# Building fourteen of the sixteen token lists of an expert layer beside the expert products

**Trace summary.** The page is one execution under the profiler, slowest core; times in us unless marked ns, Lnnn a source line. Parts: engine busy times, 40 slices in busy tenths (PEclk is TensorE's granted clock), DMA queues, the critical chain, the costliest instruction groups (busy, mean ns, idle before and its releaser), DMA issues.

```text
span 1551.6 us, 28263 instructions
## 1 busy us (share of the span) xinstructions
PE 1360.3 (88%) x10889; PEld 765.2 (49%) x10890; DVE 606.3 (39%) x1542; ACT 305.6 (20%) x777; POOL 124.9 (8%) x374
## 2 busy tenths in 40 slices
PE   7999998899689999998599987888999599998990
PEld 4454454454555555554543433455646365555550
DVE  2169733251513111110547997666303422111115
ACT  2121133321100000001303112455601000000102
POOL 1010190001000000000200000000000100000002
PEclk9999989899789999999599998899999699999995
DMA  8523567761658999998301021332443479999975
GB/s 266 200 52 119 187 200 229 226 264 41 249 196 323 360 391 398 399 402 341 128 5 55 31 109 55 110 108 73 131 175 120 156 304 344 394 387 388 396 289 194
DMA packets 87385, 341.04 MB, mean 220 GB/s; under 512 B 25671, under 2 KB 32935, under 8 KB 73286
## 3 DMA queue, kind: packets, MB, share of 16 engines
q1 hardware_dynamic: 67246, 289.40, 50.8%
q0 software_dynamic: 10656, 37.56, 7.1%
q10 hardware_dynamic: 9344, 12.20, 2.3%
HBM read 309.00 MB, written 30.47 MB: 219 GB/s over the span
## 4 chain that ended last, share of the span: by engine, by line
PE 63%; DVE 14%; DMA 12%; SPq 4%; issue 4%; ACT 2%; POOL 1%; POOLq 0%; ACTq 0%; DVEq 0%
PE banks L1161 19%; DMA arena<-in_wstream 9%; PE banks L840 9%; PE banks L1189 8%; PE banks L1067 6%; DVE arena L1746 4%; PE banks L868 3%; SPq L458 2%; PE banks L818 2%; PE banks L987 2%; DVE arena L1874 2%; DVE arena L1868 2%; PE banks L798 1%; DVE arena L1896 1%; DVE arena L1893 1%
## 5 line engine op out<-in xcount | busy, mean ns | idle before, releaser
L1161 PE MATMUL banks<-arena 128*32 128x128 f32 (+1 forms) x4736 | 363.3, 337 | 25.5 <-DMA arena<-in_wstream 13.1
L1161 PEld LDWEIGHTS banks<-arena 128*32 128x32 f32 (+1 forms) x4736 | 242.7, 127 | 145.3 <-issue 52.7
L1189 PE MATMUL banks<-arena 128*64 128x512 f32 (+1 forms) x1184 | 173.3, 492 | 1.1 <-ACT arena L1641 1.1
L1746 DVE TENSOR_TENSOR arena<-arena,banks 128x256 f32<-128x256 f32 (+5 forms) x84 | 38.5, 459 | 278.5 <-PE banks L1161 181.2
L840 PE MATMUL banks<-arena 128*128 128x512 f32 x320 | 144.0, 605 | 0.5 <-DMA arena<-in_wstream 0.5
L2118 DVE COPY arena<-banks 128x256 f32<-128x256 f32 (+1 forms) x56 | 21.4, 382 | 295.6 <-PE banks L1174 289.3
L1746 DVE TENSOR_TENSOR arena<-banks,arena 128x512 f32<-128x512 f32 (+5 forms) x159 | 70.7, 474 | 137.0 <-ACT arena L1565 81.3
L1067 PE MATMUL banks<-arena 128*128 128x512 f32 x256 | 115.4, 609 | 3.6 <-ACT arena L1681 2.3
L868 PE MATMUL banks<-arena 128*128 128x512 f32 x256 | 118.1, 606 | 0.0
L1641 ACT ACTIVATE arena<-banks 128x512 f32<-128x512 f32 (+1 forms) x56 | 29.6, 529 | 369.3 <-PE banks L1189 369.3
L1189 PEld LDWEIGHTS banks<-arena 128*64 128x64 f32 (+1 forms) x1184 | 59.6, 123 | 83.7 <-issue 68.3
(11 more groups left out here) (278 smaller groups left out, 1419.0 us busy)
## 6 DMA issues: line engine op xcount, KB each, us to landing
arena<-in_wstream SPq DMA_DIRECT2D x109, 2048.0 KB, 13.2
arena<-in_fox_kt SPq DMA_DIRECT2D x64, 256.0 KB, 3.1
arena<-in_fox_v SPq DMA_DIRECT2D x64, 256.0 KB, 3.0
arena<-in_dsa_page SPq DMA_DIRECT2D x64, 256.0 KB, 3.1
expert_rows<-arena ACTq DMA_DIRECT2D x76, 128.0 KB, 9.1
expert_rows<-arena POOLq DMA_DIRECT2D x1, 6656.0 KB, 19.4
hn_scratch<-arena POOLq DMA_DIRECT2D x8, 512.0 KB, 2.9
expert_rows<-arena ACTq DMA_DIRECT2D x68, 32.0 KB, 8.2
```

The costliest lines, as they stand in the source:

```text
L1161: last = mm(bank(b, 0, 4 * n, n * j, n * j + n), x[:, c, :], w[:, c, 4 * n * j:4 * n * j + 4 * n], start=(c == 0), stop=(c == DC - 1))
L1189: last = mm(bank(3, 0, 8 * n, n * q, n * q + n), ht2[g % 2][:, 128 * i + n * j:128 * i + n * j + n], w[:, c, 8 * n * q:8 * n * q + 8 * n], ...
L1746: return v.tensor_tensor(out, x, y, op)
```

**Old kernel.**

- time, median of 3 runs: 1546.62 us (1541.4 to 1553.47)
- the profiled execution: its time, its span: 1553.47 us, 1551.6 us
- TensorE matmul (PE) busy: 1360.3 us, 88%
- VectorE (DVE) busy: 606.3 us, 39%
- ScalarE (ACT) busy: 305.6 us, 20%
- GpSimd (POOL) busy: 124.9 us, 8%
- chain that ended last: PE 63%, DVE 14%, DMA 12%
- gate and up products (L1161): 363.3 us in 4736 matmuls
- down products (L1189): 173.3 us in 1184 matmuls

**Task.**

```python
def hier_moe(h, w_group, b_group, w_router, b_router, w_gate, w_up, w_down):
    ...
    g_w, g_idx = lax.top_k(jax.nn.softmax(g_logits, axis=-1), 1)
    ...
    e_in = e_logits[jnp.arange(m), g_idx[:, 0]]
    top_v, top_i = lax.top_k(e_in, TOP_K_INNER)
    top_w = jax.nn.softmax(top_v, axis=-1) * g_w
    expert_id = g_idx * E_PER_GROUP + top_i
    combine = jnp.einsum('mk,mke->me', top_w, jax.nn.one_hot(expert_id, N_EXPERTS, dtype=jnp.float32))
    y = jnp.zeros((m, d), jnp.float32)
    for e in range(N_EXPERTS):
        hid = jax.nn.silu(x2 @ w_gate[e]) * (x2 @ w_up[e])
        y = y + combine[:, e:e + 1] * (hid @ w_down[e]).astype(jnp.float32)
    return y.astype(h.dtype).reshape(n, t, d)
```

**Modification.** The lists of experts 0 and 1 are built first, from the places of all tokens (`posm`, -1 where a token is not the expert's). The one-hot matrices of the other fourteen experts are built tile by tile (`dmat`) behind the first two groups of the expert products; their matmuls, with one column of token numbers each, stand behind the down product of group 0 (tile 0) and the up product of group 2 (tiles 1 to 4). `list_order` moves from ahead of the expert products to group 2. The declarations of the buffers are left out here.

```diff
@@ -1121,15 +1120,23 @@
                 last = mm(bank(2, 0, NE), ones16, mask16[:, s, :], start=(s == 0), stop=(s == NT - 1))
             last.then_inc(S(f"pos_mm{l}"), 1)
 
-            pe.wait_ge(S(f"placed{l}"), upto(f"placed{l}", 1))
-            for n in range(2 * NT):
-                last = mm(bank(5, 0, NE), slot_of[:, n, :], tok_of[:, n, :], start=(n == 0), stop=(n == 2 * NT - 1))
-            last.then_inc(S(f"list_mm{l}"), 1)
-            pe.wait_ge(S(f"extra{l}"), upto(f"extra{l}", 1))
-            for n in range(2 * NT):
-                last = mm(bank(2, 16, 16 + NE, 0, 32), slot_x[:, n, :], tok_of[:, n, :], start=(n == 0),
-                          stop=(n == 2 * NT - 1))
-            last.then_inc(S(f"extra_mm{l}"), 1)
+            pe.wait_ge(S(f"early{l}"), upto(f"early{l}", 1))
+            for e in range(2):
+                for t in range(NT):
+                    last = mm(bank(5, 16 + e, 17 + e), d_early[:, t, e, :], tokid16[:, t:t + 1], start=(t == 0),
+                              stop=(t == NT - 1))
+            last.then_inc(S(f"early_mm{l}"), 1)
+
+        def lists(l, t):
+
+            pe.wait_ge(S(f"dmat{l}"), upto(f"dmat{l}", t + 1))
+            for e in range(NE - 2):
+                last = mm(bank(5, e, e + 1), dmat[t][:, e, :], tokid16[:, t:t + 1], start=(t == 0 and e == 0),
+                          stop=(t == NT - 1), skip_group_check=True)
+            last = mm(bank(5, NE, NE + 1, 0, 32), d_extra[:, t, :], tokid16[:, t:t + 1], start=False,
+                      stop=(t == NT - 1), skip_group_check=True)
+            if t == NT - 1:
+                last.then_inc(S(f"tok_mm{l}"), 1)
 
         def turn_x(l, s):
             par, n = s % 2, min(32 * UNITS[s], 128)
@@ -1204,15 +1211,18 @@
                     turn_hid(g - 1)
                 if off == 0:
                     landed(s, 1)
-                if g == 1:
-                    pe.wait_ge(S(f"tok{l}"), upto(f"tok{l}", 2))
                 if g > 1:
                     pe.wait_ge(S(f"ht_ev{l}"), upto(f"ht_ev{l}", g - 1))
                 part_features(1 + g % 2, g3(slots[l][s % 2][1], DC), x, n).then_inc(S(f"up_mm{l}"), 1)
+                if g == 2:
+                    for t in range(1, NT):
+                        lists(l, t)
                 if g == ENDS[s] - 1 and s + 1 < NE:
                     turn_x(l, s + 1)
                 if g > 0:
                     down(g - 1)
+                if g == 1:
+                    lists(l, 0)
             turn_hid(GROUPS - 1)
             down(GROUPS - 1)
 
@@ -2007,38 +2017,43 @@
             tt(wts[:, NT:2 * NT], wts[:, 0:NT], sm[4][:, 0:NT], ALU.mult).then_inc(S("dve_chain"), 1)
             dve.wait_ge(S("dve_chain"), chained())
 
-            tt(tok_of.rearrange("p (k t) e -> p k t e", k=2), oh_both.rearrange("p k (t e) -> p k t e", t=NT),
-               tokid16[:, 0:NT].unsqueeze(1).unsqueeze(3).broadcast_to([128, 2, NT, NE]), ALU.mult)
             dve.wait_ge(S(f"pos_mm{l}"), upto(f"pos_mm{l}", 1))
             step(v.tensor_copy(pos, g3(bank(1, 0, NT * NE), NT)))
             v.tensor_copy(cnt, bank(2, 0, NE))
-            some = rt_buf(416, 2 * NT * NE)
-            step(tt(g3(some, 2), oh_both, bc_mid(at("A3", 2456, NT * NE), 2), ALU.mult))
-            step(v.tensor_reduce(pos_of, some.rearrange("p (n e) -> p n e", e=NE), X, ALU.add))
-            tt(slot_of, bc_mid(slot16, 2 * NT), bc_last(pos_of, 128), ALU.is_equal).then_inc(S(f"placed{l}"), 1)
-            step(v.tensor_scalar(pos_x, pos_of, -float(CAP), None, ALU.add))
-            tt(slot_x, bc_mid(slot16[:, 0:32], 2 * NT), bc_last(pos_x, 32), ALU.is_equal).then_inc(S(f"extra{l}"), 1)
+            step(v.scalar_tensor_tensor(out=posm, in0=pos, scalar=1.0, in1=mask16, op0=ALU.add, op1=ALU.mult))
+            step(v.tensor_scalar(posm, posm, -1.0, None, ALU.add))
+            tt(d_early, slot16.unsqueeze(1).unsqueeze(1).broadcast_to([128, NT, 2, 128]), bc_last(posm[:, :, 0:2], 128),
+               ALU.is_equal).then_inc(S(f"early{l}"), 1)
             step(v.scalar_tensor_tensor(out=key, in0=cnt, scalar=16.0, in1=kofs, op0=ALU.mult, op1=ALU.add))
             step(tt(g3(square, NE), bc_mid(key, NE), bc_last(key, NE), ALU.is_gt))
             step(v.tensor_reduce(rank, g3(square, NE), X, ALU.add))
-            dve.wait_ge(S(f"list_mm{l}"), upto(f"list_mm{l}", 1))
-            v.tensor_copy(tok_f, bank(5, 0, NE))
-            v.tensor_copy(tok_u[:, 0:2], bank(5, 0, 2)).then_inc(S(f"tok{l}"), 1)
+            dve.wait_ge(S(f"early_mm{l}"), upto(f"early_mm{l}", 1))
+            v.tensor_copy(tok_u[:, 0:2], bank(5, 16, 18)).then_inc(S(f"tok{l}"), 1)
             step(tt(chosen, bc_mid(rank, NE), bc_last(rho, NE), ALU.is_equal))
             step(tt(g3(square, NE), chosen, bc_mid(blocks, NE), ALU.mult))
             step(v.tensor_reduce(block_f, g3(square, NE), X, ALU.add))
             v.tensor_copy(block_i, block_f[0:1, :]).then_inc(S(f"ranked{l}"), 1)
 
+        def first_lists(l):
+
+            step(tt(g3(square[:, 0:NT * NE], NT), posm, bc_mid(chosen[:, 2, :], NT), ALU.mult))
+            step(v.tensor_reduce(pos_x, g3(square[:, 0:NT * NE], NT), X, ALU.add))
+            step(v.tensor_scalar(pos_x, pos_x, -float(CAP), None, ALU.add))
+            tt(d_extra, bc_mid(slot16[:, 0:32], NT), bc_last(pos_x, 32), ALU.is_equal)
+
+        def list_places(l, t):
+
+            tt(dmat[t], bc_mid(slot16, NE - 2), bc_last(posm[:, t, 2:NE], 128), ALU.is_equal)\
+                .then_inc(S(f"dmat{l}"), 1)
+
         def list_order(l):
 
             some = square[:, 0:(NE - 2) ** 2].rearrange("p (s e) -> p s e", e=NE - 2)
-            step(tt(some, chosen[:, 2:NE, 2:NE], bc_mid(tok_f[:, 2:NE], NE - 2), ALU.mult))
-            v.tensor_reduce(tok_s, some, X, ALU.add)
-            dve.wait_ge(S(f"extra_mm{l}"), upto(f"extra_mm{l}", 1))
-            step(tt(tok_f[0:32, :], chosen[0:32, 2, :], bank(2, 16, 16 + NE, 0, 32), ALU.mult))
-            step(v.tensor_reduce(pos_x[0:32, 0:1], tok_f[0:32, :], X, ALU.add))
-            v.tensor_copy(tok_u[0:32, NE:NE + 1], pos_x[0:32, 0:1])
-            v.tensor_copy(tok_u[:, 2:NE], tok_s).then_inc(S(f"tok{l}"), 1)
+            dve.wait_ge(S(f"tok_mm{l}"), upto(f"tok_mm{l}", 1))
+            step(tt(some, chosen[:, 2:NE, 2:NE], bc_mid(bank(5, 0, NE - 2), NE - 2), ALU.mult))
+            step(v.tensor_reduce(tok_f[:, 0:NE - 2], some, X, ALU.add))
+            v.tensor_copy(tok_u[:, 2:NE], tok_f[:, 0:NE - 2])
+            v.tensor_copy(tok_u[0:32, NE:NE + 1], bank(5, NE, NE + 1, 0, 32)).then_inc(S(f"tok{l}"), 1)
 
         def row_bases(l):
 
@@ -2117,7 +2132,6 @@
                 n = 4 * PARTS[g][2]
                 v.tensor_copy(ht2[g % 2][:, 0:n], bank(1 + g % 2, 256, 256 + n)).then_inc(S(f"ht_ev{l}"), 1)
 
-            list_order(l)
             inputs(0)
             for g, (s, off, n) in enumerate(PARTS):
                 if g > 0:
@@ -2128,6 +2142,16 @@
                     .then_inc(S(f"hid{l}"), 1)
                 if g == ENDS[s] - 1 and s + 1 < NE:
                     inputs(s + 1)
+                if g == 0:
+                    first_lists(l)
+                    dve.wait_ge(S(f"hn_out{l}_0"), upto(f"hn_out{l}_0", 48))
+                    dve.wait_ge(S(f"hn_out{l}_1"), upto(f"hn_out{l}_1", 32))
+                    list_places(l, 0)
+                if g == 1:
+                    for t in range(1, NT):
+                        list_places(l, t)
+                if g == 2:
+                    list_order(l)
                 if g == 4:
                     row_bases(l)
                     row_keys(l)
```

More of the change, by code:

```diff
@@ L109 @@
     (10, "out_mm out_add"),
-    (NT, "hn hn_t xt sq ms root combined"),
-    (1, "route_mm mask pos_mm placed extra list_mm ranked tables extra_mm turns row_u qbd"),
+    (NT, "hn hn_t xt sq ms root combined dmat"),
+    (1, "route_mm mask pos_mm early early_mm ranked tables tok_mm turns row_u qbd"),
     (2, "tail_mm tail_ev route_dve route_act tok"),
@@ L273, in trunk @@
     tail_t = at("QT", 0, TOK)
[L274 to L277, removed]
+    dmat = [g3(x.bitcast(F16), NE - 2) for x in [at("WORK", 1024 * i, 896) for i in range(4)] + [at("A3", 720, 896)]]
+    d_early = at("A3", 0, 640).bitcast(F16).rearrange("p (t e s) -> p t e s", t=NT, e=2)
+    d_extra = g3(at("A3", 640, 80).bitcast(F16), NT)
     rho, caps, bases, kofs, blocks = [at("A3", 1616 + 16 * i, NE) for i in range(5)]
@@ L285, in trunk @@
     block_i = at("A3", 2352, NE, 0, 1).bitcast(I32)
+    pos_x = at("A3", 2368, NT)
     cnt = at("A3", 2424, NE)
@@ L289, in trunk @@
     delta = at("A3", 2536, NE)
-    tok_s = at("A3", 900, NE - 2)
     places = [g3(at("WORK", 2048 + 320 * i, 320).bitcast(F16), NT) for i in range(2)]
@@ L316, in trunk @@
     wts = rt_buf(166, 2 * NT)
-    oh_both = g3(rt_buf(256, 160), 2)
+    posm = g3(rt_buf(176, 80), NT)
     oh = [g3(rt_buf(256 + 80 * i, 80), NT) for i in range(2)]
```

**Effect.** The edit cost 0.9% of the run time.

| | before | after |
|---|---|---|
| time, median of 6 runs each | 1546.81 us (1541.4 to 1553.47) | 1559.4 us (1553.99 to 1566.49) |
| ratio after to before | | 1.009, 95% interval 1.0068 to 1.0111 |
| VectorE busy | 606.3 us | 624.3 us |

A forecast was written before the change was run, and what follows sets the result against it. The prediction took the matmul engine to bound both expert stages. Per layer -1 + 2.3 + 5.3 + 2 = +8.6 us, +17 us for two layers; it forecast 1563 us, range 1548 to 1574.

The forecast's parts named there:

- TensorE bounds the start of the expert stage: Both expert stages: matmul records between 448 and 530 us follow almost without a gap, so delays there reach the end.
- The first gather comes 1 us earlier per layer: Way to the first gather: the 320-element build, small vector operations and a copy leave the chain, about -1 us per layer.
- Five late builds on VectorE cost nothing: Lists of the other fourteen experts: five 1792-element builds, about 2.1 us each, fit into vector-engine gaps at no cost.
- 75 list matmuls cost 2.3 us: One-column matmuls on the full matmul engine: likely +2.3 us per layer, at most 3.2 us.
- TensorE waits 5.3 us for the third gather: After the last list matmul: 9.9 us landing plus 1.5 us vector work and issue, less 6.1 us of products, per layer.
- The wait lowers the clock by 2 us: Matmul engine after the third gather's wait: a lower clock adds about 2 us per layer, as after a 3.58 us gap.
- The rival that the prediction named: Third gather lands in its shortest 4.2 us: no wait or clock loss, +1.3 us per layer, 1549 us; no separate chance.
- The terms were added: Sum per layer of first gather, list matmuls, gather wait and clock: -1 + 2.3 + 5.3 + 2 = +8.6 us.

The follow-up runs named there:

- the interleaved kernel: The changed kernel with the 60 list matmuls of tiles 1 to 4 placed four at a time between group 2's up matmuls; 1591.97 us, ratio 1.0292.

**Why the total came near and where the steps went wrong.**

The prediction was 1563 us, +16 us; measured were 1559.4 us, +12.6 us with an interval of 1.0068 to 1.0111. It gave "slower by over 1%" a chance of 0.52 and "within 1%" 0.45; the measured 0.9% is the second.

The main cause of the measured slowdown is the late list matmuls on TensorE, 15 behind the down product of group 0 and 60 in a row behind the up product of group 2. They lengthen the stretch from the down product of group 0 to that of group 2 twice: by their own time, 2.7 us per layer, and by the half clock that follows them, 1.7 us per layer. With the third expert's gather taken early and these matmuls kept, that stretch was 4.4 us longer than before the change in each layer, and the kernel 7.4 us slower (1553.29 against 1545.92 us). With the matmuls and the late gather both gone, the stretch was 18.40 us, as before the change. The late gather, issued only after the last list matmul, adds the remaining 2.4 and 2.2 us of the 6.8 and 6.6 us by which the change lengthened the stretch. This is the split when the gather is taken early first. With the matmuls taken out and the gather left late, the stretch was longer still, 29.7 and 30.4 us against 25.2 and 25.0 us: the late gather is a delay of its own, which the matmuls largely cover.

- **TensorE bounds the start of the expert stage.** Right. What was added there between two products came out at the end: 6.81 + 6.58 us of longer stretch, and 12.6 us of time.
- **The first gather comes 1 us earlier per layer.** The issue did, by 1.12 and 1.14 us, but only layer 1 kept it (1.15 us). In layer 0 the transposes began 0.16 us later than before. There a weight load issued ahead of the gather was still in flight, and in all seven kernels traced the transposes started 0.3 to 1.6 us after that load landed; that the load is the cause was not tried by itself.
- **Five late builds on VectorE cost nothing.** Right in the stretch: with the builds kept and the list matmuls and the late gather removed, it matched that of the kernel before to 0.01 us, though VectorE was busy 18 us more in the changed kernel.
- **75 list matmuls cost 2.3 us.** They cost 2.7 us: 0.64 us behind the down product of group 0 and 2.08 us behind the up product of group 2.
- **TensorE waits 5.3 us for the third gather.** This step failed, on both sides of its sum. The wait for the gather itself was zero, and that for its extra rows, a second small gather behind it, 1.07 and 0.77 us. The landing was taken as the median of all gathers, 9.9 us; this gather landed within 7.3 us. And the products that TensorE runs in the meantime were put at 6.1 us; they took 5.87 us before (461.46 to 467.33), but 8.77 us now (460.90 to 469.67), slowed by the half clock and by gaps. Landing times are not one population. In the changed kernel the next weight load was issued 1.53 us behind the gather. With the list matmuls removed and the gather left late, the weight load came 0.42 us behind it, the transposes started only 13.06 us after the gather's issue, and TensorE did wait, 4.50 us and 1.03 us. The Trainium skill's "Trainium Kernel Development and Optimization", Key Constraints, says that transfers issued from the SyncE, ScalarE and GpSimd queues all run on the same 16 DMA engines and interleave; the two landing times agree with that, though the lead was not changed by itself.
- **The wait lowers the clock by 2 us.** The size was near, 1.7 us, but not the reason. The clock fell from 1.00 to 0.50, the lower of its two levels (1.2 of 2.4 GHz), directly behind the list matmuls, with TensorE busy throughout and the gather not yet waited for. It fell alike with the gather early. With the same matmuls spread among the up matmuls it stayed at 1.00. The Trainium skill's "TensorE: Matmul & The Clock Gate", Part 1, describes a clock gate with these two levels that follows how busy the engine has been. The two levels agree with this trace; but the records here show the engine busy in full while the clock fell, so a busy record is no sign that the clock holds. What the prediction described does exist: with the matmuls removed and the gather left late, the clock fell around the waits, and the down product behind them took 6.07 us for 3.58 us. It is not what happened in the changed kernel. The rival that the prediction named, no wait and no loss of clock, 1549 us, had the wait nearly right and the clock wrong.
- **The terms were added.** They overlap. The late gather alone lengthened the stretch by 11.3 and 12.0 us, the list matmuls alone by 4.4 us, both by 6.8 and 6.6 us. The gather landed while the slow products ran.

That the total came near is luck. For the wait and the clock 5.3 + 2 us per layer were forecast; the late gather and the half clock cost 2.3 + 1.7 us. This miss of 3.3 us was made smaller by the list matmuls, 0.4 us dearer than forecast, and by the first gather, which won back 0.5 us per layer on average in place of 1 us.

What stays open: gaps of 0.26 to 1.02 us in the gate product behind the late gathers, with no releaser in the trace. They stand where three gathers are issued in a row and not in the kernel with the third gather early. In layer 0, 1.26 us of the late gather's 2.37 us lies in that product (3.95 against 2.69 us); the wait makes up the rest.

**What to carry to other kernels.**

Work that is small in busy time is not small on the engine that bounds the stage: price it with the clock that follows it, read from the granted clock and not from the busy share. Here a landing time went with the traffic beside it, so take it from a gather with the same neighbours, and ask whether the change moves those neighbours. An earlier issue need not be an earlier landing: 1.12 us of it gained nothing in layer 0, with a weight load still in flight. Two delays that run side by side are not added, and removing one alone can bring out more of the other than the whole change cost.

**What the runs showed of the hardware.**

- Sixty one-column matmuls in a row, 2.08 us, were followed by a half clock with no idle time directly before it; the down and gate products behind them took 2.59 and 2.69 us in layer 0 for 1.75 and 1.86 us.
- The same matmuls cost far more among others: four f16 matmuls and the pair of f32 records before them took 0.76 us per step, so the up product with 60 of them took 12.48 us, where 3.60 us and 2.08 us stood apart. Each of the 15 insertions thus costs about 0.45 us beyond its own time ((12.48 - 5.68) / 15). This was the same to 0.01 us in both layers of the interleaved kernel.
- A gather of 64 rows landed 4.5 and 3.8 us after its issue where the next 2 MB weight load was issued 1.56 and 2.07 us behind it, and 10.0 and 9.7 us after it where the load came 0.43 us behind. The lead was not changed by itself.
